# A hybrid backbone layer: the delta rule's step with another order of work on four engines, values subtracted from PSUM, two copies fewer, decay rows fetched two steps ahead

### What is the reference?

```python
def gated_delta_chunked(q, k, v, log_g, beta, s0):
    ...
    gam = jnp.cumsum(log_g, axis=-1)
    diff = gam[..., :, None] - gam[..., None, :]
    dec_incl = masked_exp(diff, incl)
    dec_strict = jnp.where(strict, dec_incl, 0.0)
    kb = k * beta[..., None]
    m = jnp.einsum('bhnid,bhnjd->bhnij', kb, k) * dec_strict
    a = m + jnp.eye(CHUNK, dtype=q.dtype)
    u = lax.linalg.triangular_solve(a, v * beta[..., None], ...)
    w = lax.linalg.triangular_solve(a, kb * jnp.exp(gam)[..., None], ...)
    qk = jnp.einsum('bhnid,bhnjd->bhnij', q, k) * dec_incl
    ...
    def step(s, xs):
        u_c, w_c, qk_c, qd_c, kd_c, gl_c = xs
        v_new = u_c - jnp.einsum('bhck,bhkv->bhcv', w_c, s)
        o = jnp.einsum('bhck,bhkv->bhcv', qd_c, s) + jnp.einsum('bhij,bhjv->bhiv', qk_c, v_new)
        s = gl_c[..., None, None] * s + jnp.einsum('bhck,bhcv->bhkv', kd_c, v_new)
        return s, o
```

### What does the change do?

SP fetches the decay rows of chunk n + 2 in step n, and of chunk 1 ahead of the first step; its loop is written out by itself, with 33 passes. PE starts a step with late_grown(2) and has its blocks in another order. DVE, ACT and POOL have theirs in another order as well. `residual_end` subtracts the values straight from PSUM (`pd`, side 1), so that the copy `vtake` to `vt` is gone, and `qs`, which writes into the other side of `pd`, waits for `z_ready`. The late inverse stays in `tt2` through level 4 and `tz`, so that the copy `keep_inverse` to `ttb` is gone, and `hand_tt`, which overwrites `tt2`, waits for `tz_done`. The wait for `s_ready` and for the keys moves from kv to ks.

```diff
@@ SP @@
-
-                def body(i, n, a, c, pre):
-                    if pre:
-                        sp.wait_ge(d_ready, at(i, n, 1, 1))
-                        load_rows(i, n + 1)
+                    sp.wait_ge(d_ready, 1)
+                    load_rows(None, 1)
+
+                def body(i, n):
+                    if i is not None or n < NCH - 2:
+                        sp.wait_ge(d_ready, at(i, n, 1, 2))
+                        load_rows(i, n + 2)
+                    if i is not None or n < NCH - 1:
                         sp.wait_ge(kkq_done, at(i, n, 1, 1))
                         load_kqa(i, n + 1)
-                    if a:
-                        if c:
-                            sp.wait_ge(qs_done, at(i, n, 1, 0))
+                    if i is not None or 0 < n < NCH:
+                        sp.wait_ge(qs_done, at(i, n, 1, 0))
+                    if i is not None or n < NCH:
                         load_kqvb(i, n)
-                    if c:
+                    if i is not None or n:
                         store(i, n - 1)
-                steps(sp, first, body)
+                first()
+                body(None, 0)
+                with sp.Fori(0, NCH - 3) as i:
+                    body(i, 1)
+                for n in range(NCH - 2, NCH + 1):
+                    body(None, n)
                 sp.wait_ge(o_out, 32 * NCH + 1)
@@ PE @@
                     def kv():
-                        pe.wait_ge(kqvb_in, at(i, m, 32, 32))
-                        pe.wait_ge(s_ready, at(i, m, 1, 1))
                         pe.sem_inc(go, 1)
                         turn(side(pd, 0), chan(kqvb, 0), 1)
                         turn(side(pd, 1), chan(kqvb, 2)).then_inc(kv_turned, 1)
 
                     def ks():
+                        pe.wait_ge(kqvb_in, at(i, m, 32, 32))
+                        pe.wait_ge(s_ready, at(i, m, 1, 1))
                         pe.wait_ge(o_ready, at(i, m, 1, 1))
                         pe.sem_inc(go, 1)
                         to_tokens(side(pb, 0), chan(kqvb, 0), of_state).then_inc(ks_done, 1)
 
                     def qs():
-                        pe.wait_ge(vt_ready, at(i, m, 1, 1))
+                        pe.wait_ge(z_ready, at(i, m, 1, 1))
                         pe.sem_inc(go, 1)
                         to_tokens(side(pd, 0), chan(kqvb, 1), of_state, False).then_inc(qs_done, 1)
 
                     def tz():
                         pe.wait_ge(pred2_done, at(i, m, 3, 3))
-                        pe.wait_ge(z_ready, at(i, m, 1, 1))
                         pe.sem_inc(go, 1)
-                        across(side(pb, 1), tile(ttb), tile(z)).then_inc(tz_done, 1)
+                        across(side(pb, 1), tile(tt2), tile(z)).then_inc(tz_done, 1)
 
+                    if c:
+                        late_grown(2)
                     if a:
                         gram()
                     if c:
+                        late_product(3)
+                        ks()
                         kv()
-                        late_grown(2)
-                        late_product(3)
+                        late_grown(3)
                     if a:
                         product(0)
-                    if c:
-                        late_grown(3)
-                        ks()
-                    if a:
-                        grown(0)
                     if c:
                         late_product(4)
                         qs()
                     if a:
-                        product(1)
+                        grown(0)
                     if c:
                         late_grown(4)
                     if a:
-                        grown(1)
+                        product(1)
                     if c:
                         tz()
                     if a:
+                        grown(1)
+                    if c:
+                        kdvn()
+                    if a:
                         product(2)
                     if c:
-                        kdvn()
                         amvn()
                 steps(pe, first, body)
 
@@ ACT @@
-                    def keep_inverse():
-                        act.wait_ge(pred2_done, at(i, m, 3, 2))
-                        if i is not None or m:
-                            act.wait_ge(tz_done, at(i, m, 1, 0))
-                        nc.scalar.activation(ttb[:, :, :, :], tt2[:, :, :, :], ACT.Copy).then_inc(ttb_ready, 1)
-
...
 
                     def hand_tt():
                         act.wait_ge(pred_done, at(i, n, 2, 2))
+                        if c:
+                            act.wait_ge(tz_done, at(i, m, 1, 1))
                         nc.scalar.activation(tt2[:, :, :, :], tt[:, :, :, :], ACT.Copy).then_inc(tt2_ready, 1)
-
-                    def vtake():
-                        act.wait_ge(kd_ready, at(i, m, 1, 1))
-                        nc.scalar.activation(heads_first(vt), pd[:, :, 1], ACT.Copy).then_inc(vt_ready, 1)
 
                     def vntake():
                         act.wait_ge(tz_done, at(i, m, 1, 1))
@@ -1361,21 +1361,17 @@
...
                         keep_am()
-                        vtake()
                         late_take(3)
+                    if pre:
+                        distances(i, n + 1)
+                        decays(i, n + 1)
                     if a:
                         take(0)
-                    if pre:
-                        distances(i, n + 1)
-                    if c:
-                        keep_inverse()
-                    if pre:
-                        decays(i, n + 1)
                     if c:
                         late_take(4)
                     if a:
+                        hand_nn()
                         take(1)
-                        hand_nn()
                     if c:
                         vntake()
@@ POOL @@
-                    if c:
-                        pool.wait_ge(s_ready, at(i, m, 1, 1))
-                        pool.wait_ge(colb_ready, at(i, m, 1, 1))
-                        nc.gpsimd.tensor_tensor(s1[:, :, :, :], s[:, :, :, :], col(glb[:, :, :]), ALU.mult).then_inc(s1_ready, 1)
+                    if pre:
+                        gaps(i, n + 1)
                     if a:
                         pool.wait_ge(tt_half, at(i, n, 1, 1))
                         pool.wait_ge(c_ready, at(i, n, 1, 1))
                         nc.gpsimd.tensor_tensor(tt[:, :, :, :], tt[:, :, :, :], c2[:, :, :, :], ALU.add).then_inc(tt_init, 1)
                     if pre:
                         pool.wait_ge(tt_init, at(i, n, 1, 1))
-                        gaps(i, n + 1)
                         seeds(i, n + 1)
+                    if c:
+                        pool.wait_ge(s_ready, at(i, m, 1, 1))
+                        pool.wait_ge(colb_ready, at(i, m, 1, 1))
+                        nc.gpsimd.tensor_tensor(s1[:, :, :, :], s[:, :, :, :], col(glb[:, :, :]), ALU.mult).then_inc(s1_ready, 1)
@@ DVE @@
-                        t = tt2
                         if l == 2:
                             dve.wait_ge(tt2_ready, at(i, m, 1, 1))
-                        if l == 4:
-                            dve.wait_ge(ttb_ready, at(i, m, 1, 1))
-                            t = ttb
                         dve.memset(carry[:, l:l + 1], 0.0)
-                        dve.copy_predicated(heads_first(t), blocks(K_LV + 2 * l).bitcast(I32), pc[:, :, 0]).then_inc(pred2_done, 1)
+                        dve.copy_predicated(heads_first(tt2), blocks(K_LV + 2 * l).bitcast(I32), pc[:, :, 0]).then_inc(pred2_done, 1)
...
                     def residual():
+                        dve.wait_ge(colb_ready, at(i, m, 1, 1))
                         dve.wait_ge(ks_done, at(i, m, 1, 1))
                         dve.tensor_tensor(heads_first(z), pb[:, :, 0], heads_first(col(colb[:, Q_EG - 3])), ALU.mult).then_inc(z_half, 1)
 
                     def residual_end():
                         dve.wait_ge(z_half, at(i, m, 1, 1))
-                        dve.wait_ge(vt_ready, at(i, m, 1, 1))
-                        dve.tensor_tensor(z[:, :, :, :], z[:, :, :, :], vt[:, :, :, :], ALU.subtract).then_inc(z_ready, 1)
+                        dve.wait_ge(kv_turned, at(i, m, 1, 1))
+                        dve.tensor_tensor(heads_first(z), heads_first(z), pd[:, :, 1], ALU.subtract).then_inc(z_ready, 1)
...
-                    if a:
-                        decay()
                     if c:
                         late_block(2)
                     if a:
+                        decay()
                         attend()
                     if c:
+                        residual()
+                        late_block(3)
                         keys()
-                        late_block(3)
-                        residual()
+                        residual_end()
                     if a:
                         grow_block(0)
                     if c:
-                        residual_end()
+                        late_block(4)
```

(3 more changed lines are left out.)

8 lines of the change are left out of this document (4 added, 4 removed).

### What did one profiled run look like?

The page is one execution under the profiler, slowest core; times in us unless marked ns, Lnnn a source line. Parts: engine busy times, 40 slices in busy tenths (PEclk is TensorE's granted clock), DMA queues, the critical chain, the costliest instruction groups (busy, mean ns, idle before and its releaser), DMA issues. The chain is left out here.

```text
span 3771.8 us, 114554 instructions
## 1 busy us (share of the span) xinstructions
PE 3270.4 (87%) x49145; PEld 2736.9 (73%) x49145; DVE 1995.1 (53%) x2896; ACT 1669.3 (44%) x2453; POOL 1715.4 (45%) x1364
## 2 busy tenths in 40 slices
PE   6899999999968788775677566999999999999998
PEld 3677888888857777764666535878877887787877
DVE  5488510111025555555666667665565546657575
ACT  5566422442135565552444424564454453323243
POOL 0211222333035555532666337546646656656564
PEclk8899999999979999995877867999999999999999
DMA  5133443353233333324433365766675666645453
GB/s 199 48 68 73 101 101 95 107 139 114 70 99 112 112 114 113 109 86 116 114 103 91 134 211 183 234 228 197 199 249 173 204 204 248 245 161 220 177 223 123
DMA packets 438348, 555.94 MB, mean 147 GB/s; under 512 B 119788, under 2 KB 355664, under 8 KB 413656
## 3 DMA queue, kind: packets, MB, share of 16 engines
q1 hardware_dynamic: 411936, 514.10, 42.7%
q10 hardware_dynamic: 20536, 21.58, 1.7%
q0 software_dynamic: 5632, 16.78, 1.5%
HBM read 354.42 MB, written 197.97 MB: 146 GB/s over the span
## 5 line engine op out<-in xcount | busy, mean ns | idle before, releaser
L3015 PE MATMUL o_pg<-o_t_hi,o_s_hi 128*128 128x512 f32 x2016 | 793.4, 394 | 47.1 <-ACT o_part L3062 13.0
L3017 PE MATMUL o_pg<-o_t_lo,o_s_hi 128*128 128x512 f32 x2016 | 790.2, 392 | 0.0
L3018 PE MATMUL o_pg<-o_t_hi,o_s_lo 128*128 128x512 f32 x2016 | 789.9, 392 | 0.0
L600 PE MATMUL p_pg<-h_hi,p_whi 128*128 128x512 f32 (+1 forms) x1384 | 531.6, 384 | 9.5 <-DVE p_wlo L827 9.5
L600 PE MATMUL p_pg<-h_lo,p_whi 128*128 128x512 f32 (+1 forms) x1384 | 519.4, 375 | 0.0
L600 PE MATMUL p_pg<-h_hi,p_wlo 128*128 128x512 f32 (+1 forms) x1384 | 519.3, 375 | 0.0
L3015 PEld LDWEIGHTS o_pg<-o_t_hi,o_s_hi 128*128 128x128 f32 x2016 | 381.8, 189 | 137.7 <-DVE o_s_lo L3222 35.7
L3018 PEld LDWEIGHTS o_pg<-o_t_hi,o_s_lo 128*128 128x128 f32 x2016 | 381.9, 189 | 80.1
L3017 PEld LDWEIGHTS o_pg<-o_t_lo,o_s_hi 128*128 128x128 f32 x2016 | 381.7, 189 | 78.7
L3222 DVE TENSOR_TENSOR o_s_lo<-o_raw,o_s_hi 128x512 fp32r<-128x512 f32 x288 | 267.5, 931 | 202.6 <-ACT o_s_hi L3051 202.6
L600 PEld LDWEIGHTS p_pg<-h_hi,p_whi 128*128 128x128 f32 x1384 | 262.4, 190 | 61.0 <-DVE p_wlo L827 9.8
(11 more groups left out here) (334 smaller groups left out, 6669.3 us busy)
## 6 DMA issues: line engine op xcount, KB each, us to landing
o_raw<-in_w_mlp SPq DMA_DIRECT2D x32, 1024.0 KB, 6.4
scr_f<-o_xf SPq DMA_DIRECT2D x64, 512.0 KB, 8.1
o_raw<-scr_f SPq DMA_DIRECT2D x32, 1024.0 KB, 5.3
scr_w<-o_pre SPq DMA_DIRECT2D x16, 1792.0 KB, 7.1
o_t_raw<-scr_w SPq DMA_DIRECT2D x28, 1024.0 KB, 4.9
g_kqvb<-scr_kqv SPq DMA_DIRECT2D x72, 384.0 KB, 3.5
o_xf<-scr_x SPq DMA_DIRECT2D x22, 1024.0 KB, 7.7
p_raw<-in_w_in SPq DMA_DIRECT2D x38, 512.0 KB, 5.8
```

The source lines that it names most:

```text
L600: last = nc.tensor.matmul(pg[0:m, bank, 0:n], w[:, q, k, 0:m], h[bank][:, k, :], start=(k == 0 and j == 0), stop=(k == KT - 1 and j == 2))
L3015: nc.tensor.matmul(out, s_hi[:, q, k, :], t_hi[:, q, k, :], start=(not more and k == 0), stop=False, skip_group_check=more)
L3017: nc.tensor.matmul(out, s_hi[:, q, k, :], t_lo[:, q, k, :], start=False, stop=False, skip_group_check=more)
L3018: last = nc.tensor.matmul(out, s_lo[:, q, k, :], t_hi[:, q, k, :], start=False, stop=(k == 3), skip_group_check=more)
```

### How long did it take before?

| | |
|---|---|
| three runs, median | 3767.53 us (3765.86 to 3768.72) |
| the profiled execution | 3773.59 us |
| its span, first to last instruction | 3771.8 us |
| delta rule, first matmul to last result | about 1067 to 1703 us of the span |
| mean TensorE clock granted | 0.935 of full speed |

### What happened to the run time?

Run time went down by 0.55%.

| | median | spread | runs |
|---|---|---|---|
| before | 3767.53 us | 3760.82 to 3770.13 | 5 |
| changed | 3747.06 us | 3738.38 to 3754.00 | 5 |

The ratio is 0.9945, 95% interval 0.9930 to 0.9960: faster, by 20.5 us, where 30.6 were forecast. A repeat (the last of the experiments) gave 0.9946. 3747.1 lies within the range of 3723 to 3753, but 10 us above the forecast and above its own range (3730 to 3743). By the time alone rival 1 (3745) is nearer than the forecast, so the experiments have to say which mechanism it was.

What follows compares the result with a forecast made beforehand. A circle of waits through the decay rows was taken to bound the step. New step 15.49 us against 16.39: (33 + 1) x 0.90 = 30.6 off 3767.5 gives 3736.9; own range 3730 to 3743, 8 of 10 in 3723 to 3753.

Steps and rivals of the forecast that it cites:

- rival 1: Chunk loop: only the earlier rows count, the PE and DVE order costs what it saves; step 15.73, 3745 us, chance 0.15.
- the circle through the rows: Loop of waits from SP's store and row transfers through POOL, ACT and the levels; rows cost 0.66 us a step.
- The rows two steps ahead: SP's fetch for POOL's gaps: issued about 1.6 us into the step, the wait goes; 0.66 us gained by itself.
- The levels in the new order: One circle through both chunks, from late_grown(2) to the next: 15.49 us a step against 16.39, 0.90 saved.
- Outside the clean steps: Steps before and behind the clean 33 of the loop: one step's gain for all together, 4 us either way.
- The two copies given up: On ACT, vtake and keep_inverse, some 0.6 us each, not counted twice; qs waiting for z costs 0.49 a step.
- The subtraction: On DVE, from PSUM: 0.69 us, step 15.49; 1.13 was kept for the range, step 15.93.
- Rival 3: DVE or PE has qs ready earlier and take(0) binds: 15.00 us a step, 3720 us, chance 0.06.
- Rival 4: POOL's gaps waits for late rows, holding seed, product(0) and early levels: 20.0 us a step, 3890 us, chance 0.03.
- Rivals 2 and 5: Chunk loop: subtraction stays long, 3752 us, chance 0.12; or an unseen circle holds the step, about 3767, chance 0.06.

Runs made afterwards that it cites:

- the combination: The changed kernel with grown(0) ahead of qs, the two waits exchanged and, in the first step, POOL's gaps behind the seed's addition: 3725.44 us, ratio 0.9890.

### Why was the prediction right or wrong?

- *What bounded the kernel.* Right: the circle through the rows. With the rows alone the step falls from 16.41 to 15.78 (forecast 15.73, so 0.62 for 0.66), and while the rows were in it the shorter subtraction did not move it.
- *The rows two steps ahead.* Right: POOL's wait for them is gone. They are issued at 1594.40, 1.94 into the step (forecast 1.6).
- *The levels in the new order.* The walk was right in its chain and its order, and all but two of its handovers are within some hundredths. The step that failed is the sum of 15.49: late_block(2) and late_product(3) were given 0.08 and 0.15 from rows of the old order, where no register operation stands behind the late wait; in the new order one does, and they took 0.18 and 0.27. With the waits exchanged the step is 15.46. So the mechanism held and 0.18 of the 0.90 a step was mis-sized. Over the 33 steps of the loop, 24.6 us were gained instead of 29.7: 5.1 of the 10 us.
- *"Outside the clean steps".* Wrong by sign: I counted one step's gain, 0.9, for the first and last steps. They cost 1.5: 1.07 ahead of the first store shown and 0.4 behind the last (41.15 to the phase's end before, 41.56 after). The first product(0) waits 2.07 longer, but taking that away did not shorten the stretch, so the cause of the 1.07 stays open. The changed kernel's stretch of half clock in step 1, told above, lies in it, but what it costs was not measured. That is 2.4 of the 10 us. The last 2.7 are within the spread of the medians.
- *The two copies given up.* ttb at nothing: right. That of vt in the old order is -0.56, and the forecast named the cause (qs waits for z), but put its price at 0.49 in the new order; letting grown(0) go ahead of qs gave back 0.43.
- *The subtraction.* Right, 0.67, not 1.13. By the port rule of the Trainium skill (SBUF — State Buffer, "SBUF: two separate sides") two SBUF inputs on VectorE and a GpSimd operation exclude each other, and the runs agree both ways round: 674 ns with two SBUF inputs and POOL starting later, 1411 ns at the median beside POOL with vt put back; POOL's own operations behind such a subtraction took 1.50 (vt put back) and 1.62 (rows alone). The alternative kept in the range, that the layout or place of z was slow, is out.
- *Rival 1* came close in number (15.73 for 15.67), and of the changed kernel as it stands its claim is nearly true: 0.62 of the 0.73 come from the rows, and measured against the rows alone (15.78) all the rest brings 0.11, where the forecast had 0.24. But it is not that the new order brings nothing. With the rows early and the subtraction from PSUM in both, the step is 16.35 in the old order and 15.67 in the new: the order (with the copy to ttb, worth 0.02) brings 0.68, and the subtraction from PSUM had cost 0.56. And against the rows alone the gain grows to 0.32 with the two waits exchanged, and to 0.73 with grown(0) ahead of qs besides.
- *Rival 3* named that second part rightly, and its 15.00 is what the combination reached (15.05), but it takes a change of order on PE, not luck. *Rival 4* has the right mechanism with 20.0 for 21.57; the clock was missing. *Rivals 2 and 5* did not happen.

### What carries over to other kernels?

Walk the circle of waits with durations and handovers from rows, and for each handover look what the program still has to do behind the wait that comes last. A register operation for a further wait is enough to make it late; with the waits that pass early put first, it is done by then. A handover read in one order of work need not hold in another. Ahead of a block in an in-order queue ask which of two ready blocks the circle needs, and let the other one go second. An edit tried while another wait covers it reads as nothing (16.39 without vt, 16.41 with it); take the cover away before judging it.

### What did the hardware show that I had not expected?

- A register operation for a second wait, behind the wait that comes last, goes with a handover longer by 0.10 us on DVE and 0.12 on PE, although the operation itself lasts 0.03 to 0.04. A second wait without one goes with 0.06 and 0.15 in the kernel before, no more than a single wait.
- A TensorE idle time of 4.35 us was followed by blocks at a granted clock of 0.50 (1.10 to 1.13 us instead of 0.69), and the mean over many such steps is 0.90: a long wait on this engine costs more than its length, while the waits of up to 0.8 in the changed kernel's loop leave it at 1.00. With vt put back, a wait of 2.03 to 2.10 in every step was followed by blocks at half clock in nine steps of 31 only, so two equal steps can differ by 0.8 us.
- DVE with two SBUF inputs and POOL: the one that starts second is the one that gets long, 1.33 and 1.41 for 0.67 on DVE, 1.49 and 1.50 for 1.05 and 1.62 for 1.27 on POOL.
